# Reordering the first two slabs and the weight loads of a fused hybrid decoder block

## The diff under test

- Slab 0's four x tiles are loaded first, then the halo tile (into space of mT), then the tables. Slab 1's x tiles wait for the q weights.
- The input weights are stored as nine pieces, each contiguous per partition, in the order kv, q, pu, z, pz and four gate pieces; every weight load is issued on GpSimd at the start, ahead of its first row statistic.
- The scaling of slab 0 and of the halo tile is on VectorE (CPV); it was on ScalarE (CP). There are eight columns for row statistics where there were four.
- Identity and rotation matrices come with the constants; the masks are converted at the first ROT; an Exp activation on zeros stands at ScalarE's start.
- Slab 1's a1 is done whole before slab 0's attention, and slab 0's attention has an order of its own, with slab 1's queries at its end.

```diff
-C_K, C_V, C_PU, C_Q, C_Z, C_PZ, C_G0, C_G1 = 0, 128, 256, 768, 1280, 1792, 2304, 3328
-CS_GAIN, CS_PSC, CS_SINK, CS_INVC, CS_NEGH, NCST = 0, 8, 12, 20, 84, 85
+PIECES = (("kv", 256), ("q", 512), ("pu", 512), ("z", 512), ("pz", 512), ("g0a", 512), ("g1a", 512), ("g0b", 512),
+          ("g1b", 512))
+CS_GAIN, CS_PSC, CS_SINK, CS_INVC, CS_NEGH, CS_ID, NCST = 0, 8, 12, 20, 84, 85, 341
 HALO = -1
+NST = 8
...
     def a1(s):
-        head = s <= 1
         for t in range(2):
             pl.add("LX", s, t)
             pl.add("SQ", s, t)
-        if head:
-            for t in (2, 3):
-                pl.add("LX", s, t)
-                pl.add("SQ", s, t)
         pl.add("CP", s, 0)
         pl.add("CP", s, 1)
         yield
         pl.add("LT", s)
         for t in range(NT):
-            norm_tile(s, t)
-            if t + 2 < NT and not head:
+            chunk("TR", s, t)
+            if t + 2 < NT:
                 pl.add("LX", s, t + 2)
                 pl.add("SQ", s, t + 2)
-            if s > 0 and 0 < t < 3:
+            if 0 < t < 3:
                 chunk("V", s, t - 1)
             if t + 2 < NT:
                 pl.add("CP", s, t + 2)
             yield
-        if s == 0:
-            chunk("QK", HALO, 4)
-            chunk("ROT", HALO, 4)
-            chunk("V", HALO, 0)
-            for g in range(4):
-                chunk("HP", HALO, g)
-            for t in range(NT):
-                chunk("V", 0, t)
-            yield
-        else:
-            chunk("V", s, 2)
-            yield
+        chunk("V", s, 2)
+        yield
         chunk("QK", s, 4)
-        if s > 0:
-            chunk("V", s, 3)
+        chunk("V", s, 3)
...
-    pl.add("SQ", HALO, 0)
-    pl.add("CP", HALO, 0)
-    norm_tile(HALO, 0)
-    pl.add("WMID")
-    g1 = a1(1)
-    drive([chain(a1(0), a2(0))], g1)
-    pl.add("WLATE")
-    drive([b(0), g1], on_qfree=a2(1))
+    def head():
+
+        for t in range(NT):
+            pl.add("SQ", 0, t)
+            pl.add("CPV", 0, t)
+            if t > 0:
+                chunk("TR", 0, t - 1)
+        pl.add("SQ", HALO, 0)
+        pl.add("CPV", HALO, 0)
+        chunk("TR", 0, 3)
+        chunk("QK", 0, 4)
+        chunk("TR", HALO, 0)
+        for t in range(NT):
+            chunk("V", 0, t)
+        chunk("ROT", 0, 4)
+        chunk("QK", HALO, 4)
+        chunk("V", HALO, 0)
+        chunk("QK", 0, 0)
+        chunk("ROT", HALO, 4)
+        for c in range(1, 4):
+            chunk("QK", 0, c)
+            chunk("ROT", 0, c - 1)
+        for g in range(4):
+            chunk("HP", HALO, g)
+        chunk("ROT", 0, 3)
+        chunk("PU", 0, 0)
+        pl.add("PF", 0, 0)
+        for t in range(NT):
+            pl.add("LX", 1, t)
+        pl.add("SQ", 1, 0)
+        pl.add("SQ", 1, 1)
+        pl.add("CP", 1, 0)
+        pl.add("CP", 1, 1)
+        pl.add("LT", 1)
+        for t in range(NT):
+            chunk("TR", 1, t)
+            if t + 2 < NT:
+                pl.add("SQ", 1, t + 2)
+                pl.add("CP", 1, t + 2)
+        chunk("QK", 1, 4)
+        for t in range(NT):
+            chunk("V", 1, t)
+        chunk("ROT", 1, 4)
+
+    def pool_item(s, g):
+        pz(s, g)
+        if g < 3:
+            chunk("PU", s, g + 1)
+            pl.add("PF", s, g + 1)
+
+    def b0():
+
+        for t in range(NT):
+            pl.give(pl.two("S", 0, t, 0))
+            chunk("Z", 0, t)
+            pl.give(pl.two("S", 0, t, 1))
+            if t > 0:
+                chunk("FT", 0, t - 1)
+                pool_item(0, t - 1)
+            pv = pl.two("PV", 0, t, 0)
+            if t == 3:
+                chunk("QK", 1, 0)
+            pl.add("PV1", 0, t)
+            pl.add("FD", 0, t)
+            pl.give(pv)
+        pool_item(0, 3)
+        chunk("QK", 1, 1)
+        chunk("ROT", 1, 0)
+        chunk("FT", 0, 3)
+        for c in (2, 3):
+            chunk("QK", 1, c)
+            chunk("ROT", 1, c - 1)
+        chunk("ROT", 1, 3)
+        chunk("PU", 1, 0)
+        pl.add("PF", 1, 0)
+
+    head()
+    b0()
...
+        xhalo = mT[:, 0:4, :].rearrange("p k t -> p (k t)").bitcast(F32)
...
-                e.dma_start(out=xa[0][:, :], in_=x_h[:, :]).then_inc(sem("x0"), 16)
+                def load_x(st):
+                    s, i = st[1], xslot[st]
+                    r0 = s * W + st[2] * 128
+                    src = x_h[:, :] if s == HALO else x_c[r0:r0 + 128, :]
+                    e.dma_start(out=xbuf[i], in_=src).then_inc(sem(f"x{i}"), 16)
+
+                def tables(s):
+                    c0 = 128 + s * W
+                    e.dma_start(out=cs[:, :], in_=cos_d[:, c0:c0 + W]).then_inc(sem("cs"), 16)
+                    e.dma_start(out=sn[:, :], in_=sin_d[:, c0:c0 + W]).then_inc(sem("sn"), 16)
+
+                load_x(("LX", 0, 0))
                 e.dma_start(out=cst[:, :], in_=cst_d[:, :]).then_inc(sem("cst"), 16)
-                e.dma_start(out=rm[:, :], in_=idr_d[:, 128:256]).then_inc(sem("rm"), 16)
-                e.dma_start(out=qf[0][:, 0:128], in_=idr_d[:, 0:128]).then_inc(sem("id"), 16)
-                e.dma_start(out=tf[:, 0:512], in_=msk_d[:, :]).then_inc(sem("msk"), 16)
+                for t in range(1, NT):
+                    load_x(("LX", 0, t))
+                load_x(("LX", HALO, 0))
+                tables(0)
                 e.dma_start(out=csh, in_=cos_d[:, 0:128]).then_inc(sem("csh"), 16)
                 e.dma_start(out=snh, in_=sin_d[:, 0:128]).then_inc(sem("snh"), 16)
+                e.dma_start(out=tf[:, 0:512], in_=msk_d[:, :]).then_inc(sem("msk"), 16)
+                e.wait_ge(sem("w_q"), 16)
                 for st in pl.steps:
                     k, s = st[0], (st[1] if len(st) > 1 else None)
                     if k in ("LX", "LR"):
                         i, was = xslot[st], xprev[st]
-                        if was is not None and was[0] == "LX":
+                        if was[0] == "LX" and was[1] == 0:
+                            e.wait_ge(sem("dve_xs"), nth[("CPV",) + was[1:]])
+                        elif was[0] == "LX":
                             e.wait_ge(sem("act_xs"), nth[("CP",) + was[1:]])
-                        elif was is not None:
+                        else:
                             e.wait_ge(sem(f"out{i}"), 16 * nth_out(was))
-                        r0 = s * W + st[2] * 128
-                        e.dma_start(out=xbuf[i][:, :], in_=x_c[r0:r0 + 128, :]).then_inc(sem(f"x{i}"), 16)
+                        load_x(st)
                     elif k == "LT":
-                        if s > 0:
-                            e.wait_ge(sem("dve_rope"), nth[("ROT", s - 1, 3)])
-                        c0 = 128 + s * W
-                        e.dma_start(out=cs[:, :], in_=cos_d[:, c0:c0 + W]).then_inc(sem("cs"), 16)
-                        e.dma_start(out=sn[:, :], in_=sin_d[:, c0:c0 + W]).then_inc(sem("sn"), 16)
-                    elif k == "WLATE":
-                        e.dma_start(out=fg[:, :], in_=fg_d[:, :]).then_inc(sem("fg"), 16)
+                        e.wait_ge(sem("dve_rope"), nth[("ROT", s - 1, 3)])
+                        tables(s)
+                        if s == 1:
+                            e.dma_start(out=fg[:, :], in_=fg_d[:, :]).then_inc(sem("fg"), 16)
 
...
-                e.memset(vA[:, :, :, :], 1.0).then_inc(sem("pool_ones"), 1)
-                wcols(C_K, 256, "kv")
-                wcols(C_PU, 512, "pu")
-                wcols(C_Q, 512, "q")
-                wcols(C_Z, 512, "z")
+                e.memset(den[:, :], 0.0).then_inc(sem("pool_zero"), 1)
+                c0 = 0
+                for name, n in PIECES:
+                    wload(w_in[name][:, :, :].rearrange("p k n -> p (k n)"), w_in_d[:, c0:c0 + 8 * n], name)
+                    c0 += 8 * n
+                    if name == "kv":
+                        e.memset(vA[:, :, :, :], 1.0).then_inc(sem("pool_ones"), 1)
+                    if name == "pu":
+                        wload(pw[:, :, :], pw_d[:, :, :], "pw")
+                    if name == "pz":
+                        wload(w_bp[:, :, :], w_bp_d[:, :, :], "bp")
+                        wload(w_ba[:, :, :], w_ba_d[:, :, :], "ba")
+                wload(w_out[:, :, :], w_out_d[:, :, :], "out")
                 e.wait_ge(sem("cst"), 16)
...
-                    elif k == "WMID":
-                        wload(pw[:, :, :], pw_d[:, :, :], "pw")
-                        wcols(C_PZ, 512, "pz")
-                    elif k == "WLATE":
-                        wload(w_bp[:, :, :], w_bp_d[:, :, :], "bp")
-                        wload(w_ba[:, :, :], w_ba_d[:, :, :], "ba")
-                        wcols(C_G0, 1024, "g0")
-                        wcols(C_G1, 1024, "g1")
-                        wload(w_out[:, :, :], w_out_d[:, :, :], "out")
...
+                e.wait_ge(sem("pool_zero"), 1)
+                e.activation(out=rden[:, :], in_=den[:, :], func=AF.Exp).then_inc(sem("act_warm"), 1)
...
+                    if k == "CPV":
```

(92 more changed lines are left out.)

48 lines of the change are left out of this document (15 added, 33 removed).

## The computation

```python
h = rms_norm(x, norm_gain[l])
proj = h @ w_in[l]                       # 1024 -> 4352
pool_u, pool_z, q, k, v, attn_z, gate_logits = jnp.split(proj, SPLIT_POINTS, axis=-1)
pooled = causal_multiscale_pool(pool_u)  # trailing mean minus token, per group
pooled = jnp.einsum('bsgc,gcd->bsgd', pooled, pool_w[l]).reshape(B, S, POOL_WIDTH) * pool_scale[l]
pool_branch = (pooled * jax.nn.silu(pool_z)) @ w_branch_pool[l]
q = apply_rope(q.reshape(B, S, N_Q_HEADS, HEAD_DIM), cos, sin)
k = apply_rope(k.reshape(B, S, N_KV_HEADS, HEAD_DIM), cos, sin)
v = v.reshape(B, S, N_KV_HEADS, HEAD_DIM)
o = sliding_window_gqa_with_sinks(q, k, v, attn_sinks[l])   # 128-query blocks, own and previous keys
attn_branch = (o * jax.nn.silu(attn_z)) @ w_branch_attn[l]
gates = jax.nn.sigmoid(gate_logits).reshape(B, S, N_BRANCHES, D_MODEL)
merged = gates[:, :, 0] * pool_branch + gates[:, :, 1] * attn_branch
x = x + merged @ w_out[l]
return rms_norm(x, final_gain)
```

## The kernel as it stood

| | |
|---|---|
| median of 3 runs | 506.14 us (504.29 to 506.6) |
| profiled execution | 504.13 us, span 502.4 us (cores 494.4 to 502.4) |
| TensorE busy | 429.8 us, 86% |
| VectorE, ScalarE, GpSimd busy | 246.7, 176.8, 141.9 us |
| mean granted TensorE clock | 0.963 on the slowest core |
| chain: TensorE, DMA, VectorE, issue | 66%, 11%, 7%, 6% |

### One profiled run, no edit

How to read it: one execution, slowest core, us unless ns; L and a number is a source line. 1 busy time by engine, 2 the same in 40 slices (tenths; PEclk the granted TensorE clock), 3 DMA queues, 4 the chain that set the end, 5 groups by cost and what they waited for, 6 DMA issues and landing times.

```text
span 502.4 us, 7294 instructions; the slowest of 8 cores (494.4 to 502.4 us)
## 1 busy us (share of the span) xinstructions
PE 429.8 (86%) x2322; PEld 198.9 (40%) x2322; DVE 246.7 (49%) x351; ACT 176.8 (35%) x283; POOL 141.9 (28%) x202
## 2 busy tenths in 40 slices
PE   0096789879999998999999989999999888999750
PEld 0082244334444444443444445434444433444320
DVE  1041565857465644665666534673445545332232
ACT  2530644422374424233374225133424321312110
POOL 5200342431224422221346131122341612322121
PEclk9997889989999999999999999999999998999895
DMA  8999389999004000342050001430000004400042
GB/s 158 241 240 194 60 152 182 162 169 165 12 13 155 2 0 2 125 169 84 1 157 12 2 0 43 167 126 0 3 1 0 1 22 168 147 2 0 1 146 104
DMA packets 18773, 42.59 MB, mean 85 GB/s; under 512 B 1328, under 2 KB 7088, under 8 KB 18736
## 3 DMA queue, kind: packets, MB, share of 16 engines
q0 software_dynamic: 11824, 21.63, 22.1%
q1 hardware_dynamic: 6912, 20.49, 13.1%
HBM read 46.97 MB, written 8.39 MB: 110 GB/s over the span
## 4 chain that ended last, share of the span: by engine, by line
PE 66%; DMA 11%; DVE 7%; issue 6%; POOL 5%; ACT 4%; DVEq 0%; ACTq 0%; POOLq 0%; SPq 0%
PE ps L522 37%; DMA sb_w_in<-w_in_l 8%; PE ps L655 7%; PE ps L630 5%; PE ps L641 5%; PE ps L534 4%; PE ps L590 3%; PE ps L564 3%; DMA sb_ro<-x_c 1%; PE ps L606 1%; DMA out_c<-sb_ro 1%; POOL sb_pA L476 1%; DVE sb_ro L896 1%; POOL sb_mT L492 1%; DVE sb_sz L875 1%
## 5 line engine op out<-in xcount | busy, mean ns | idle before, releaser
L522 PE MATMUL ps<-sb_hT,sb_w_in 128*128 128x512 bf16 (+1 forms) x968 | 225.2, 383 | 3.6 <-DMA sb_w_in<-w_in_l 3.6
L522 PEld LDWEIGHTS ps<-sb_hT,sb_w_in 128*128 128x128 bf16 x968 | 93.3, 101 | 117.2 <-issue 24.3
L492 POOL TENSOR_TENSOR sb_mT<-sb_sg 128x512 bf16<-128x512 f32 x32 | 42.3, 1323 | 140.8 <-DVE sb_sg L889 140.8
L655 PE MATMUL ps<-sb_w_out,sb_mT 128*128 128x512 bf16 x256 | 61.9, 394 | 8.2 <-DVE sb_ro L896 4.3
L885 DVE SCALAR_TENSOR_TENSOR sb_sg<-sb_sg,ps 128x512 f32<-128x512 f32 x32 | 21.9, 684 | 50.0 <-PE ps L630 50.0
L740 ACT ACTIVATE sb_sg<-ps 128x512 f32<-128x512 f32 x32 | 19.1, 596 | 75.1 <-POOL sb_mT L492 61.6
L534 PE MATMUL ps<-sb_w_in,sb_hT 128*128 128x128 bf16 (+1 forms) x264 | 40.9, 301 | 4.2 <-DVE sb_hT L778 4.0
L859 DVE TENSOR_TENSOR sb_PT<-sb_PT,sb_msk 128x1024 bf16<-128x1024 bf16 x32 | 26.5, 827 | 34.5 <-ACT sb_PT L726 34.4
L753 ACT ACTIVATE sb_sg<-sb_ro 128x1024 bf16<-128x1024 f32 x16 | 16.9, 1057 | 70.3 <-DVE sb_ro L896 70.3
L655 PEld LDWEIGHTS ps<-sb_w_out,sb_mT 128*128 128x128 bf16 x256 | 25.1, 101 | 39.6 <-issue 15.7
L726 ACT ACTIVATE sb_PT<-ps 128x1024 bf16<-128x1024 f32 x32 | 32.7, 1020 | 13.2 <-PE ps L590 13.0
(11 more groups left out here) (71 smaller groups left out, 434.9 us busy)
## 6 DMA issues: line engine op xcount, KB each, us to landing
sb_ro<-x_c SPq DMA_DIRECT2D x20, 512.0 KB, 3.5
out_c<-sb_ro POOLq DMA_DIRECT2D x16, 512.0 KB, 3.0
sb_xa<-x_c SPq DMA_DIRECT2D x12, 512.0 KB, 7.0
sb_w_in<-w_in_l POOLq DMA_DIRECT2D x4, 1024.0 KB, 43.1
sb_w_in<-w_in_l POOLq DMA_DIRECT2D x2, 2048.0 KB, 38.8
sb_w_out<-w_out_l POOLq DMA_DIRECT2D x1, 2048.0 KB, 55.2
sb_cs<-cosT SPq DMA_DIRECT2D x4, 256.0 KB, 2.8
sb_sn<-sinT SPq DMA_DIRECT2D x4, 256.0 KB, 3.3
```

Of the source, the lines that this page charges most:

```text
L492: e.tensor_tensor(out=mT[:, st[2], :], in0=sg0[:, :], in1=sg1[:, :], op=ALU.add).then_inc(sem("pool_m"), 1)
L522: mm = e.matmul(bank(bankof[st], n), lhsT=w_in[:, kc, c0:c0 + 128], rhs=hT[s % 2][:, kc, 0:n], start=(kc == 0), stop=(kc == 7))
L655: mm = e.matmul(bank(y + half), lhsT=mT[:, kc, t * 128:(t + 1) * 128], rhs=w_out[:, kc, half * 512:(half + 1) * 512], start=(kc == 0), sto ...
```

## Timing with the edit

The edit cost 3.4% of the run time.

The changed kernel takes 522.14 us (median of 4 runs, 520.1 to 523.87) against 505.22 us beside it: a ratio of 1.0342, 95% interval 1.0279 to 1.0406. It is slower by 17 us; 15 us less than the old time had been forecast. The profiled execution took 520.1 us. Its span on the slowest core is 518.2 to 518.3 us, 15.9 us longer than before.

A forecast was written before the change was run, and what follows sets the result against it. Steady state was taken as TensorE-bound (86% busy), the change acting ahead of it: idle before the second slab's attention falls from 39.2 to about 24 us, so 506.1 - 15 = 491 us, range 482 to 500.

The forecast's parts named there:

- 12 us of idle TensorE before the first transpose: Start of the kernel: idle time left on TensorE before its first transpose, 12 us of about 24 left.
- 7 while the tiles come: Slab 0's head: 7 us of TensorE idle left while VectorE scales tiles and evicts transposes of five tiles.
- 1 or 2 at the q weights: Slab 0's queries: only 1 or 2 us of TensorE idle left at q, after a 40.15 us wait for weights before.
- The q weights were to land at 25 us instead of 44: Weight loads: about 4.9 MB ahead of q at 230 to 242 GB/s takes about 21 us, so q lands near 25.
- the prediction counted idle time alone: Up to the second slab's attention: nearly all 82.5 us of TensorE work stays; only the 39.2 us idle can shrink.
- 3 or 4 us in slab 0's attention, which loses slab 1's transposes as filling: Slab 0's attention: 3 or 4 us of TensorE idle left, part of about 24 of 39.2 us.
- kept the busy time: Up to the second slab's attention: arithmetic is unchanged, so nearly all 82.5 us of TensorE busy time stays.
- The prediction's own way to a slower time: Head and slab 0's attention: q held to 35 us, 20 us more idle, about 509 us; chance of slower 0.04.
- 95 had been estimated: Remaining weights: 9 MB at 161 GB/s, or 56 us, in by about 95 us, just ahead of the merge.

## Afterwards

### Why the prediction was wrong

It said that the time would fall from 506.1 to 491 us, in a range of 482 to 500 us. The kernel took 522.14 us, 1.0342 (1.0279 to 1.0406) of the time beside it.

**The main cause is the order of the plan behind slab 0's queries, not the loads.** The changed kernel does slab 1's normalisation, keys and values as one block ahead of slab 0's attention. That block took 23.4 us (49.4 to 72.8 us), with 11.2 us of TensorE work in it. With the block spread over slab 0's attention, its first two squares and scalings taken beside slab 0's queries, and each load left as it was, the kernel took 505.53 us: 16.6 us came back. The second cause is one step's place on VectorE: the pooling subtraction, which waits for GpSimd's sums, stood ahead of the attention's division and gating. With that step alone moved behind them the kernel took 512.96 us, 9.2 us better. Both moves together gave 500.99 us, 0.9948 (0.9922 to 0.9974) of the kernel before, so the two orders account for all of the loss and had hidden a gain of half a percent. And the kernel before, given only slab 1's block as a whole, but with its squares still beside slab 0's queries, became 7.0 us slower (511.27 us). So a block whose squares are done beforehand costs 7.0 us there; that the remaining 9.6 of the 16.6 us come from the squares being late is a subtraction between two different kernels, and not shown by a run.

**The head was forecast nearly right, but part of its gain was not in the sum.** The head is all work up to the end of slab 0's queries and first pool chunk. The prediction counted 12 us of idle TensorE before the first transpose, 7 while the tiles come and 1 or 2 at the q weights, some 20.5 us in all. The trace has the first transpose at 14.34 us and 22.2 us of idle time up to 49.4 us (27.25 us busy). The q weights were to land at 25 us instead of 44; SyncE, which waits for them before it loads slab 1's x, goes on at 27.7 us. Slab 0's queries and first pool chunk end 13.7 us earlier than before (49.4 against 63.1 us on the slowest cores; over all eight, about 48 to 49 against 56.5 to 63.1 us). But the prediction counted idle time alone, and of that only 9.4 us went (31.6 to 22.2 us). The other 4.3 us are the same matmuls at a higher granted clock, 1.00 instead of 0.92 (busy for 27.3 instead of 31.5 us), which it had put at nothing.

**The term that failed is "3 or 4 us in slab 0's attention, which loses slab 1's transposes as filling".** That is less than the old kernel had idled in that stage with the filling in it, 7.6 us from 63.1 to 121.8 us. Measured, TensorE idled 28.15 us from 49.4 to 135.6 us: 12.23 in slab 1's block and 15.92 in slab 0's attention. Its work there grew too, from 51.1 to 58.1 us at the lower clock, where the prediction had kept the busy time. The prediction saw that the filling was lost from the attention and priced only that. It did not price the block that the filling became. Nothing of slab 1 had been prepared: its x tiles were issued at 27.7 to 29.7 us, but ScalarE's list has their sums of squares behind slab 0's last copy, and ScalarE takes the first one at 50.02 us without a wait for a DMA (its timeline):

```profile
49.53 0.60 ACT L779 ACTIVATE sb_pu<-ps 128x512 f32<-128x512 f32 x1 [5.05 <-PE ps L589]
50.02 1.05 ACT L751 ACTIVATE sb_xs<-sb_xa 128x1024 bf16<-128x1024 f32 x1
```

From there square, row statistic on GpSimd, scaling, transpose and eviction follow one another. The squares of tiles 2 and 3 write their discarded output into the same two buffers that hold the scaled tiles: tile 2's waited for the transposes of tile 0 (0.32 us), tile 3's stood in ScalarE's list behind tile 2's scaling, which waited 1.55 us for GpSimd. The chain of the changed kernel in that block shows one round of it:

```profile
55.75 1.16 ACT sb_xs L751 x2
56.95 0.47 issue
57.41 0.20 POOL sb_st_ms L503
57.65 0.10 issue
57.75 0.56 POOL sb_st_rs L506
58.40 0.05 issue
58.60 0.90 issue
59.50 1.14 ACT sb_xs L751 x2
```

In the kernel before, the squares of slab 1's tiles 2 and 3 went to the probability buffers, all four stood beside slab 0's query projections, and the transposes stood between attention steps.

**The place of one step on VectorE was not read from the plan.** In both orders the pooling subtraction of group t (PF) stands ahead of the attention's division and gating of step t (FD). But in the old order the group's projection (PU) comes a step earlier, ahead of FD of step t-1, so that one gating lies between PU and PF and GpSimd has time for its sums; in the new order PU, PF and FD of step t follow one another. One row of the changed kernel has VectorE idle for 3.38 us on GpSimd's sums with the attention's sums ready, and TensorE then idle for 4.27 us in front of the next scores; the next step repeats it with 4.87 and 5.54 us, since GpSimd's sums grow from group to group, two adds of 1.07 us in the first of these steps and three in the next. The Trainium skill says in Perfetto Trace Analysis, Tensor Engine Instruction, that ScalarE, VectorE and GpSimd are strict first-in first-out; the trace agrees: the division's first step starts at 91.50 us, 0.11 us behind the start of the last pooling step, though its sums were complete at about 87 us.

**The clock made the block dearer.** The granted clock was 0.64 from 49.4 to 72.8 us. It fell while TensorE waited 5.20 us for the first scaled tile (0.86 from 52.0 to 54.6 us) and was 0.50, that is 1.2 GHz, from 54.6 to 70 us, with further waits of 3.16 and 2.37 us. Eight matmuls of 512 columns took 3.57 us there and 1.89 us at full clock. With the block spread, slab 1's stage began 15.4 us earlier (120.23 instead of 135.61 us), though only 12.2 us had been idle in the block: 3.7 us of it are busy time that fell from 85.3 to 81.6 us for the same work.

**The prediction's own way to a slower time named the right stage for the wrong reason.** It gave 509 us if q came at 35 us and z and gate weights were late, with 20 us more of idle time in slab 0's attention. In size that was near (24.7 us more than the 3 or 4, block and attention together), but no weight was waited for at all: up to 135.6 us there is no DMA among the releasers of TensorE's idle time. In the first 50 us both kernels moved 10.43 MB, in 7162 packets before and 4548 after. What the weights brought, as far as the trace shows, was their order, q ahead of the pool columns; the last gate piece was in at 100.1 us (issued at 10.64, landed 89.5 us later), where 95 had been estimated. That estimate left out the output weights, 2 MB, which landed at 112.1 us, and its own sum, 56 us behind q at 25 us, gives 81 and not 95.

**What is left open.** The scaling on VectorE and the 13 issues on GpSimd ahead of its first row statistic were not run by themselves. The first square was complete at 8.2 us and its statistic began at 12.43 us, as soon as the last issue (11.37 us, 0.99 us) was out, so the issues held the first tile back by 4.3 us. But the fourth tile's statistic, at 18.04 us, waited 2.18 us for ScalarE, whose square had waited 2.39 us for the tile's load: by then the loads set the pace, and no run shows that any of the 4.3 us would reach the end of the head. Another wait is plain in the trace: the fourth tile's transposes ended at 21.0 us, but VectorE evicted them at 23.35 us, behind the halo tile's scaling, which waited for the halo tile's statistic; TensorE then stood for 3.80 us.

### What to carry to other kernels

When a change moves a block of small dependent steps out from between other work, price it as what it becomes: the length of its own chain over all engines, with its first step's place in each in-order list, and not the filling that its old place loses. Read for each engine which step stands ahead of the one that frees the next buffer; a step that waits for a slow helper goes behind it, or its helper is started a step earlier. And measure a rearranged head at its own border (here 49.4 against 63.1 us) before judging it by the end, since a good half and a bad half can hide each other.

### What the runs showed of the hardware

- An x tile of 512 KB issued by SyncE at 50.7 us took 19.6 us to land. In that time 1.97 MB of queued weights and 2.43 MB of SyncE's own transfers went through the same DMA engines. At the end of the kernel before, the last such tile took 3.35 us. Four tiles issued together at 25.9 to 27.8 us, with the weights queued as well, took 11.0 us (median of the first two) and 16.4 us (of the other two). The Trainium skill says in DMA: Bandwidth & Descriptors, SWDGE vs HWDGE vs iDMA, that the software and hardware queues feed different queues inside each DMA engine, which takes turns between them. No run here separates such turns from the wait behind SyncE's own transfers or from the load on memory.
- Longer contiguous runs in HBM changed the total rate of the first 50 us not at all (10.43 MB in both kernels, in 7162 and 4548 packets). Within it the converting weight loads moved 4.07 MB in 60.4% of the engines' time before and 4.59 MB in 61.7% after, which works out as 135 and 149 GB/s of engine time, counted at the destination. From 90 to 100 us, with weights alone and packets of the same size in both kernels (800 and 825), the rates were 161 and 166 GB/s.
- An issue of a weight load cost GpSimd 0.76 to 0.99 us from 512 KB to 2 MB, and 0.57 us for 128 KB: 13 of them and one memset took it from 1.62 to 12.36 us.
- The eight cores of one execution are far apart at the start: slab 1's attention stage began at 113.6 to 121.8 us in the kernel before and at 111.9 to 115.3 us with both moves. Behind that border every core took 379.0 to 380.8 us before, and with both moves seven of the eight took 379.3 to 381.6 us; the slowest took 384.1 us, with one output store of 5.75 us in its chain that took 2.95 to 3.98 us on the others.
